# Seven Strassen products in five iterations of the first two up projections as well

**Profiler page.** How to read it: one execution, slowest core, us unless ns; L and a number is a source line. 1 busy time by engine, 2 the same in 40 slices (tenths; PEclk the granted TensorE clock), 3 DMA queues, 4 the chain that set the end, 5 groups by cost and what they waited for, 6 DMA issues and landing times.

```text
span 2079.6 us, 28878 instructions
## 1 busy us (share of the span) xinstructions
PE 2070.1 (100%) x10328; PEld 1737.9 (84%) x10328; DVE 1030.7 (50%) x1527; ACT 545.1 (26%) x1085; POOL 1516.4 (73%) x1551
## 2 busy tenths in 40 slices
PE   9999999999999999999999999999999999999999
PEld 8888888888788878888888888889888888898887
DVE  6566655521456665755542167436653247663100
ACT  2002111100266674211100044222353114441000
POOL 7888888867864547888877776546545786898675
PEclk9999999999999999999999999999999999999999
DMA  5333333323333223333323332223222332433333
GB/s 158 101 88 102 96 101 91 101 84 92 108 105 89 82 82 86 92 99 93 101 83 97 94 97 76 67 63 102 74 68 71 91 102 81 122 96 97 86 91 96
DMA packets 368176, 192.63 MB, mean 93 GB/s; under 512 B 8672, under 2 KB 364608, under 8 KB 368080
## 3 DMA queue, kind: packets, MB, share of 16 engines
q1 hardware_dynamic: 365280, 186.52, 31.1%
q10 hardware_dynamic: 2800, 4.83, 0.8%
HBM read 189.19 MB, written 2.13 MB: 92 GB/s over the span
## 4 chain that ended last, share of the span: by engine, by line
PE 95%; DVE 3%; ACT 1%; POOL 0%; issue 0%; DMA 0%; SPq 0%; DVEq 0%; ACTq 0%
PE PS L693 20%; PE PS L694 20%; PE PS L695 20%; PE PS L1065 3%; PE PS L1067 3%; PE PS L1066 3%; PE PS L1081 2%; PE PS L1082 2%; PE PS L1083 2%; PE PS L907 1%; PE PS L908 1%; PE PS L909 1%; PE PS L798 1%; PE PS L800 1%; PE PS L799 1%; PE PS L850 1%
## 5 line engine op out<-in xcount | busy, mean ns | idle before, releaser
L676 POOL TENSOR_TENSOR RING<-RAW,RING 128x512 fp32r<-128x512 f32 (+1 forms) x656 | 909.8, 1387 | 54.7
L673 POOL TENSOR_SCALAR RING<-RAW 128x512 fp32r<-128x512 f32 (+1 forms) x656 | 483.8, 738 | 349.5 <-PE PS L1067 92.7
L693 PE MATMUL PS<-XH,RING 128*128 128x512 f32 x1104 | 430.1, 390 | 0.0
L695 PE MATMUL PS<-XH,RING 128*128 128x512 f32 x1104 | 429.5, 389 | 0.0
L694 PE MATMUL PS<-XL,RING 128*128 128x512 f32 x1104 | 429.5, 389 | 0.0
L693 PEld LDWEIGHTS PS<-XH,RING 128*128 128x128 f32 x1104 | 207.2, 188 | 44.1 <-issue 1.1
L694 PEld LDWEIGHTS PS<-XL,RING 128*128 128x128 f32 x1104 | 207.2, 188 | 43.4 <-issue 0.2
L695 PEld LDWEIGHTS PS<-XH,RING 128*128 128x128 f32 x1104 | 207.2, 188 | 42.8
L693 PE MATMUL PS<-HH,RING 128*128 128x512 f32 x528 | 205.6, 389 | 0.0
L695 PE MATMUL PS<-HH,RING 128*128 128x512 f32 x528 | 205.4, 389 | 0.0
L694 PE MATMUL PS<-HL,RING 128*128 128x512 f32 x528 | 205.4, 389 | 0.0
(11 more groups left out here) (386 smaller groups left out, 3952.3 us busy)
## 6 DMA issues: line engine op xcount, KB each, us to landing
RAW<-in_ffn_w_up SPq DMA_DIRECT2D x88, 512.0 KB, 3.6
RAW<-in_w_in SPq DMA_DIRECT2D x52, 512.0 KB, 3.5
RAW<-in_w_ffn_in SPq DMA_DIRECT2D x44, 512.0 KB, 3.6
RAW<-in_ffn_w_down SPq DMA_DIRECT2D x32, 512.0 KB, 3.6
RAW<-in_a_w_in SPq DMA_DIRECT2D x24, 512.0 KB, 3.6
RAW<-in_b_w_qg SPq DMA_DIRECT2D x16, 512.0 KB, 3.9
RAW<-in_w_kvf SPq DMA_DIRECT2D x16, 512.0 KB, 3.8
RAW<-in_w_ffn_out SPq DMA_DIRECT2D x16, 512.0 KB, 3.9
```

Of the source, the lines that this page charges most:

```text
L673: hi = pool.tensor_scalar(WH[s][:, k0_:k1, :], RAW[r][:, k0_:k1, :], 1.0, 1.0, ALU.mult, ALU.mult)
L676: lo = pool.tensor_tensor(WL[s][:, k0_:k1, :], RAW[r][:, k0_:k1, :], WH[s][:, k0_:k1, :].bitcast(F32), ALU.subtract)
L693: pe.matmul(o, WH[s][:, k, :], xh[:, k0 + k, :], start=first and k == 0, stop=False)
L695: mm = pe.matmul(o, WL[s][:, k, :], xh[:, k0 + k, :], start=False, stop=last and k == nk - 1)
```

**Timings so far.**

| what | before |
|---|---|
| time, median of 3 runs | 2081.32 us (2081.28 to 2081.49) |
| time of the profiled execution | 2081.35 us |
| its span | 2079.6 us |
| TensorE busy (matmuls) | 2070.1 us, 100% |
| TensorE weight loads, beside them | 1737.9 us, 84% |
| VectorE busy | 1030.7 us, 50% |
| ScalarE busy | 545.1 us, 26% |
| GpSimd busy | 1516.4 us, 73% |
| chain that ended last | PE 95%, DVE 3%, ACT 1% |
| granted TensorE clock | 1.0 over the span |

**Reference program.**

```python
def conv_ffn(xn, w_up, conv_w, w_down):          # blocks 0 and 1
    up = xn @ w_up                               # 512x1024 @ 1024x5632
    a, g = jnp.split(up, 2, axis=-1)
    a = causal_dwconv(a, conv_w)                 # sum of 3 shifted copies, each times w[i]
    return (jax.nn.silu(a) * g) @ w_down

# block 2
gu = h2 @ w_ffn_in[l]
ff_gate, ff_up = gu[..., :D_FF_2], gu[..., D_FF_2:]
x = x + (jax.nn.silu(ff_gate) * ff_up) @ w_ffn_out[l]
```

**Change tried.** Blocks 0 and 1 get the Strassen form in iterations 3 to 7. The first product (p1) and the combination u2 are kept in the two halves of the result tile `a[0]`, no longer in a buffer of their own. In blocks 0 and 1 the first tap of the convolution goes to ScalarE in these iterations, and the two later taps stay on VectorE. The operands of the token sums are made over six halves of the plain iterations where three come first, and ScalarE rounds weights of the next iteration ahead of the second silu. A table load into W9 moves from the start of the second up projection to the start of the down projection behind it.

```diff
-SEVEN = {2: range(2, 8)}
+SEVEN = {0: range(3, 8), 1: range(3, 8), 2: range(2, 8)}
...
+                if name == "down1":
+                    sp.wait_ge(unit_done, ph["rest1" if 1 in SEVEN else "up1"].unit(FT // 2 - 1, 0) + 1)
                     sp.dma_start(W[9][:, 0:2 * P], T["consts"][:, C_GF:C_GF + 2 * P]).then_inc(sem("tables"), 16)
...
                 def keep_first(t):
 
                     act.wait_ge(sem("used"), used_count(l, t, 1))
-                    if t > 0:
-                        act.wait_ge(sem("combined"), combined_count(l, t - 1, 5))
-                    act.copy(P1U2[l][:, 0], PS[:, 0, 0:HALF]).then_inc(sem("taken"), 1)
+                    act.wait_ge(sem("ffn_u" if conv else "ffn_h"), l * FT + 2 * (SEVEN[l].start + t) - 1)
+                    act.copy(first_half, PS[:, 0, 0:HALF]).then_inc(sem("taken"), 1)
+
+                def first_tap(i, q):
+
+                    m = 2 * i + q
+                    act.wait_ge(sem("ffn_a"), m + l * FT + 1)
+                    act.wait_ge(sem("ffn_h"), m + l * FT - 1)
+                    act.activation(W[3 + q][:, 0:S], W[1 + q][:, 0:S], ACT.Copy,
+                                   scale=FC[:, m + l * 3 * FT:m + l * 3 * FT + 1]).then_inc(sem("taken"), 1)
...
                         act.wait_ge(sem("used"), used_count(l, t, 5))
-                        act.wait_ge(sem("ffn_u" if conv else "ffn_h"), l * FT + 2 * i - 1)
-                        to = W[1][:, 2:2 + HALF] if conv else W[3][:, 0:HALF]
-                        act.copy(to, PS[:, 0, 0:HALF]).then_inc(sem("taken"), 1)
+                        act.wait_ge(sem("combined"), combined_count(l, t, 1))
+                        act.copy(first_half, PS[:, 0, 0:HALF]).then_inc(sem("taken"), 1)
                         if more:
-                            round_use(nx)
-                            round_use(nx + 1)
-                            round_use(nx + 2)
+                            for k in range(4):
+                                round_use(nx + k)
+                        if conv:
+                            first_tap(i, 0)
+                            first_tap(i, 1)
+                        if more:
+                            round_use(nx + 4)
                         silu(i, 0)
                         if more:
-                            round_use(nx + 3)
+                            round_use(nx + 5)
+                            if conv:
+                                round_use(nx + 6)
+                                round_use(nx + 7)
+                                keep_first(t + 1)
                         silu(i, 1)
-                        if more:
-                            round_use(nx + 4)
-                            round_use(nx + 5)
                         high(i, 0)
...
                         for q in range(2):
                             dve.tensor_tensor(a[q], a[q], W[0][:, 0:S], ALU.mult).then_inc(sem("ffn_a"), 1)
-                            if with_conv:
-                                dve.wait_ge(sem("ffn_a"), m + q + l * FT + 1)
-                                convolve(m + q, q).then_inc(sem("ffn_u"), 1)
+                        if with_conv:
+                            for q in range(2):
+                                dve.wait_ge(sem("taken"), taken_count(l, t, 3 + q))
+                                later_taps(m + q, q).then_inc(sem("ffn_u"), 1)
...
                 if l in SEVEN:
                     half(0, 0)
                     operand(0)
+                    last = SEVEN[l].start - 1
+                    if last > 1:
+                        half(0, 1)
+                        operand(1)
+                        half(1, 0)
+                        operand_low(0)
+                        operand(2)
+                        half(1, 1)
+                        operand_low(1)
+                        operand_low(2)
...
+                    half(last, 0)
                     add_weights(0)
                     operand(3)
-                    operand_low(3)
-                    half(1, 1)
+                    half(last, 1, 3)
                     seven()
```

More of the change, by code:

```diff
@@ L255, in build @@
         SUM1 = at("SUM1", [P, 4, P], F32, W_at[8])
-        SUM2 = [at(f"SUM2{l}", [P, 4, P], F32, BIG + 70 * KB if l < 2 else W_at[9]) for l in range(3)]
-        P1U2 = [at(f"P1U2{l}", [P, 2, HALF], F32, BIG + 26 * KB if l < 2 else W_at[7]) for l in range(3)]
+        SUM2 = at("SUM2", [P, 4, P], F32, W_at[9])
         U3 = W[5][:, 0:HALF]
@@ L521, in changed_count, with taken_each, operand_count @@
             return KT + earlier(l, 9) + 9 * t + 6
+        def taken_each(l):
+            return 4 if l < 2 else 2
+        def operand_count(l, k):
+            return TB + sum(5 + taken_each(o) * len(SEVEN[o]) for o in sevens[:sevens.index(l)]) + k
         def taken_count(l, t, k):
-            return TB + earlier(l, 2, 5) + 5 + 2 * t + k
-        def operand_count(l, k):
-            return TB + earlier(l, 2, 5) + k
+            return operand_count(l, 5) + taken_each(l) * t + k
         def combined_count(l, t, k):
@@ L533, in added_count, with tf_count, t_count @@
             return earlier(l, 3, 8) + (6 + k if t == 0 else 11 + 3 * (t - 1) + k)
-        TF_COUNT, T_COUNT = (1, 2, 4, 10), (3, 5, 6, 11)
-        SEVEN_SRC = [[RAW[0][:, 0:4, :], SUM2[l][:, :, :], RAW[1][:, 0:4, :], SUM1[:, :, :], RAW[0][:, 4:8, :], RAW[1][:, 4:8, :],
-                     RAW[0][:, 4:8, :], RAW[2][:, 0:4, :], RAW[2][:, 4:8, :], RAW[3][:, 0:4, :], RAW[3][:, 4:8, :]] for l in range(3)]
+        def tf_count(l, c):
+            return earlier(l, 3, 8) + (1, 2, 4, 10)[c]
+        def t_count(l, c):
+            return earlier(l, 3, 8) + (3, 5, 6, 11)[c]
+        SEVEN_SRC = [RAW[0][:, 0:4, :], SUM2[:, :, :], RAW[1][:, 0:4, :], SUM1[:, :, :], RAW[0][:, 4:8, :], RAW[1][:, 4:8, :],
+                     RAW[0][:, 4:8, :], RAW[2][:, 0:4, :], RAW[2][:, 4:8, :], RAW[3][:, 0:4, :], RAW[3][:, 4:8, :]]
         loaded = [sem(f"weights_loaded{s}") for s in range(4)]
@@ L649, in seven_low @@
                         pool.wait_ge(sem("high_made"), KT + earlier(l, SEVEN_USES) + n + 1)
-                        lo = pool.tensor_tensor(WL[s][:, k, :], SEVEN_SRC[l][q], WH[s][:, k, :].bitcast(F32), ALU.subtract)
+                        lo = pool.tensor_tensor(WL[s][:, k, :], SEVEN_SRC[q], WH[s][:, k, :].bitcast(F32), ALU.subtract)
                         lo.then_inc(done, 2 if q == 6 else 1)
@@ L653, in seven_low @@
                             pool.wait_ge(done, count)
-                            pool.tensor_tensor(RAW[0][:, 4:8, :], SUM2[l][:, :, :], RAW[0][:, 4:8, :], ALU.subtract).then_inc(
+                            pool.tensor_tensor(RAW[0][:, 4:8, :], SUM2[:, :, :], RAW[0][:, 4:8, :], ALU.subtract).then_inc(
                                 sem("low_made"), 1)
@@ L773, in seven_products @@
                             if q in (1, 2, 3, 5):
-                                pe.wait_ge(sem("seven_added"), earlier(l, 3, 8) + T_COUNT[{1: 1, 2: 2, 3: 0, 5: 3}[q]])
+                                pe.wait_ge(sem("seven_added"), t_count(l, {1: 1, 2: 2, 3: 0, 5: 3}[q]))
                         elif q == 0:
@@ L1530, in round_use @@
                         act.wait_ge(loaded[2 + (q - 7) // 2], 16 * p.load_count(i, 2 + (q - 7) // 2))
-                    act.copy(WH[s][:, k, :], SEVEN_SRC[l][q]).then_inc(sem("high_made"), 1)
+                    act.copy(WH[s][:, k, :], SEVEN_SRC[q]).then_inc(sem("high_made"), 1)
                 def seven_operands():
@@ L1541, in operand_high @@
                 def operand_high(c):
-                    act.wait_ge(sem("seven_added"), earlier(l, 3, 8) + TF_COUNT[c])
+                    act.wait_ge(sem("seven_added"), tf_count(l, c))
                     act.copy(TH[:, c], TF[1 + c][:, :, :]).then_inc(sem("taken"), 1)
@@ L1557, in seven @@
                         n, nx = SEVEN_USES * t, SEVEN_USES * (t + 1)
-                        round_use(n + 7)
-                        if t > 0:
+                        if t == 0 or not conv:
+                            round_use(n + 7)
+                        if t > 0 and not conv:
                             keep_first(t)
@@ L1566, in seven @@
                         act.wait_ge(sem("used"), used_count(l, t, 5))
-                        act.wait_ge(sem("ffn_u" if conv else "ffn_h"), l * FT + 2 * i - 1)
-                        to = W[1][:, 2:2 + HALF] if conv else W[3][:, 0:HALF]
-                        act.copy(to, PS[:, 0, 0:HALF]).then_inc(sem("taken"), 1)
+                        act.wait_ge(sem("combined"), combined_count(l, t, 1))
+                        act.copy(first_half, PS[:, 0, 0:HALF]).then_inc(sem("taken"), 1)
                         if more:
-                            round_use(nx)
-                            round_use(nx + 1)
-                            round_use(nx + 2)
+                            for k in range(4):
[5 more added lines that the diff above has]
+                            round_use(nx + 4)
```

(68 more changed lines are left out.)

**After the run.** The kernel now needs 0.95% more time.

The changed kernel takes 2100.98 us (median of 4 runs, 2100.69 to 2101.26) against 2081.3 us before: a ratio of 1.0095, 95% interval 1.0082 to 1.0108. The change is slower by 19.7 us. The profiled execution's span is 2098.7 us, 19.1 more than before.

The account below looks back on a forecast made before the run. The prediction took TensorE to bound the kernel, busy for the whole span. From 2081.3 us it took off 7.8 for ten faster iterations and added 3.6 for two starts: about 2077.1, called 2077.0 us, range 2073 to 2084.5.

Parts of the forecast that it names:

- The saving: Ten more iterations take TensorE 20.98 us instead of 21.76, removing 7.8 us if the other engines keep the pace.
- I expect both to just fit: In the convolution blocks' Strassen iterations VectorE, at about 19.3 of 21 us, and GpSimd keep pace with TensorE.
- The start: Entering the Strassen form in each of two convolution blocks, with VectorE late behind the norm, costs about 1.8 us.
- The strongest way to the other side: VectorE and GpSimd slow each other: Strassen iteration 22.5 us, time about 2092 us; chance of slower by over 0.2%: 0.17.
- The moved table load: The table load moved to the next phase should land long before it is read; no size given.

**Why the prediction was wrong.**

The forecast was 2077.0 us, 4.3 us faster, with a range of 2073 to 2084.5; the kernel became 19.7 us slower. The main cause is that VectorE's instructions with two inputs in SBUF are held up by GpSimd's: with GpSimd's instructions in the Strassen iterations cut to 2 of 128 columns the kernel took 2074.97 us, 26 us less. Of the 24 us between forecast and measurement about 19 lie in the first two iterations of the new form in each block, 5 in the others.

- **The saving was right.** A Strassen iteration takes TensorE 20.98 us against 21.76 of a plain one, so ten save 7.8 us. With GpSimd's low parts nearly left out most of it came out: the kernel took 2074.97 us, 6.1 less than before.
- **"I expect both to just fit" is the step that failed, and it is the main cause.** I added the convolution's later taps at their lengths in the plain iterations, 4.8 us, to VectorE's 14.5 and got 19.3 of 21 us. The trace shows 13.7 us of other work and taps of 1.78 and 1.67 us (6.9 together), 20.56 us busy, and some 1.3 us between instructions, most of it waiting for ScalarE: 21.84 us, a pace even slower than the plain form. The price from the plain iterations was no price of VectorE alone: undisturbed a tap takes 0.75 us, and the 1.55 us that I took ended, like the later 1.78, 0.55 us behind a GpSimd instruction. In the plain iterations the second tap met less of that (0.87 us); in the new form GpSimd does nothing but subtract, 19.58 of 21.84 us, and every tap is held up. With GpSimd's instructions cut the same VectorE work took 11.92 us and the iterations 20.98 us. The Trainium skill states the rule on its page "SBUF — State Buffer", section "Who interferes with whom": an instruction of VectorE with two SBUF inputs contends with one of GpSimd that reads SBUF, for a pair of ports that only one of them holds at a time. The traces agree: 0.69 us against 1.56 for a product of two SBUF tiles, and 0.68 in both cases for one that reads PSUM and SBUF.
- **The start was sized at 1.8 us for a block; it cost 9 to 10, and 1.8 more in the second iteration.** I knew that VectorE comes late behind the norm and didn't add up its work to the last plain read. It was busy, with breaks under 0.8 us, and reached the last two reads 2.4 and 3.5 us after TensorE stood waiting for them; then the clock fell as well. With the later taps of the plain iterations left out the reads came in time and the first stage of products took its undisturbed 10.07 us, so lateness is the whole of that stage's loss; but the kernel still took 2086.98 us, because 3.3 to 4.0 us in each block came back in the second, and the pace of the later ones stayed slow. With GpSimd's instructions cut instead, and all of VectorE's work there, the first stages took 10.73 and 11.78 us and the second ones nothing extra: so GpSimd is behind most of the lateness too. A fourth plain iteration made up only 3.7 us (2095.15 us). Taking the start from the last block misled me: there VectorE has no convolution, and the first stage lost 2.5 us (12.59 against 10.07).
- **The fallen clock was a consequence, not a cause.** It stretched the first products by about 3 us in a block, but with TensorE kept busy through the waits the clock held there and the kernel took 2102.18 us: the wait came one iteration later, and the clock fell there. The path ran beside the slow products, over the landing of the next weights to VectorE's sums, which began at nearly the same time in both kernels (273.91 and 273.67 us). What the fallen clock would cost with nothing beside it no run shows.
- **The strongest way to the other side had the right mechanism and the wrong place.** I put it at 22.5 us for each iteration, 2092 us in all. The iterations settle at 21.84 us, 0.08 us each over the plain form; two thirds of all that was lost against an undisturbed stage (8.96 of 13.4 us in block 0) lies in the first one.
- **The moved table load** shows in no wait of TensorE, as forecast.

**What to carry to other kernels.**

Before work is put on VectorE beside a busy GpSimd, sort it by where its inputs lie: here a PSUM input cost the same, and two SBUF inputs up to 2.6 times as much (1.78 us against 0.68). Take that price from rows in which GpSimd runs what it will run in the new stage; a price from another stage, though GpSimd was busy there too, came out too low. When a stage changes its form, add up the in-order work of the engine that frees the buffers, from where it starts late to the last read that the next form waits for; the average busy share of the stage hides it. And where the clock falls after a wait, ask whether another engine's stream would have taken the time anyway, before the clock is blamed.

**What the runs showed of the hardware that was not expected.**

A tap on 2 columns took VectorE 1.28 us while GpSimd was at work, and one on 512 columns 0.75 us while it was idle: for such an instruction GpSimd's timing, not its own size, sets the length. Three of the four in an iteration took 1.25 to 1.33 us and ended 0.02 us after one of GpSimd's; the fourth met none and took 0.22 us. So an instruction can't be made cheap there by making it narrow. Short ones in a row are held up one by one: the four operand instructions of 256 columns, three of which met GpSimd, took 4.76 us together in the changed kernel, and 1.67 us where GpSimd's instructions were cut to 2 columns.
